# Hybrid decoder block: attention norms one block later, the last FFN channel blocks tile by tile, gates over four heads

### What is the reference?

```python
x = x + 0.5 * swiglu_ffn(rms_norm(x, g_ffn1), w_ffn1_in, w_ffn1_out)   # D 1024, D_FF 2816
h = rms_norm(x, g_mix)
rq, rk, rv, rg, dq, dk, dv, mq, gates = split(h @ w_in)                 # 13312 columns
ret = rms_norm(retention(rq, rk, rv)) * silu(rg)        # 4 heads, chunks of 128
dqn = rms_norm(dq per head and map, g_diff_q)           # 8 heads, 2 maps of 64
dkn = rms_norm(dk per head and map, g_diff_k)
a = softmax(q0 k0) - lam * softmax(q1 k1)               # causal
dif = rms_norm(a @ dv, g_diff_out) * (1 - lam_init)
mo = memory_attention(rms_norm(mq), rms_norm(mk), mv)   # 256 memory tokens
gt = sigmoid(gates)
y = gt[0] * (ret @ w_br_ret) + gt[1] * (dif @ w_br_diff) + gt[2] * (mo @ w_br_mem)
x = x + y @ w_o
x = x + 0.5 * swiglu_ffn(rms_norm(x, g_ffn2), w_ffn2_in, w_ffn2_out)
```

### What was edited?

In attention a norm matmul is issued after the projection pieces of the following block, the logarithm after the exponentials of that block, and the second function of ScalarE one block after that. VectorE copies a projection at the start of the following block. The projections ahead of the first block use four PSUM banks in place of two, and the scheduler starts a unit only where its bank is free. Gate projections move from head 7 alone to heads 4 to 7; two q and k units move from ahead of the first block into head 0. In both FFNs channel blocks 9 and 10 run tile by tile; the sums of squares and norms behind the first FFN get new places in its last units and in retention. In the output projection a norm of ScalarE comes one unit earlier. In the diff below, parts are left out.

```diff
@@ -90,7 +90,7 @@


 def ffn_cells(tag):
-    cells = [(b, t) for b in range(11) for t in range(NT)]
+    cells = [(b, t) for b in range(9) for t in range(NT)] + [(b, t) for t in range(NT) for b in (9, 10)]
     if tag == "f1":
         cells[0:8] = [(0, 0), (0, 1), (1, 0), (1, 1), (0, 2), (1, 2), (0, 3), (1, 3)]
     return cells
@@ -145,31 +145,54 @@

 def att_pre():

-    return [("dv", 0, c, 0) for c in range(16)] + [("qk", 0, t, w) for t in range(3) for w in (1, 0)]
+    dv = [("dv", 0, c, 0) for c in range(16)]
+    qk = [[("qk", 0, t, w) for w in (1, 0)] for t in range(2)]
+    return dv[:10] + qk[0] + dv[10:12] + qk[1] + dv[12:]
+
+
+def att_groups(h):
+
+    qk = [[("qk", h + 1, t, 1), ("qk", h + 1, t, 0)] for t in range(NT)] if h < 7 else []
+    if h == 0:
+        return [("qk", 0, t, w) for t in (2, 3) for w in (1, 0)] + sum(qk, [])
+    if h < 4:
+        lo, hi = ((0, 5), (5, 10), (10, 16))[h - 1]
+        dv = [("dv", 1, c, 0) for c in range(lo, hi)]
+        if h == 3:
+            return dv[:3] + qk[0] + dv[3:4] + qk[1] + dv[4:5] + qk[2] + dv[5:] + qk[3]
+        return qk[0] + dv[:1] + qk[1] + dv[1:3] + qk[2] + dv[3:4] + qk[3] + dv[4:]
+    gd = [("gd", j // 2, j % 2, 0) for j in range(8)]
+    if h == 7:
+        return gd[3:]
+    return qk[0] + qk[1] + gd[h - 4:h - 3] + qk[2] + qk[3]


 def att_fill():

-    fill = [[] for _ in range(NBLK)]
-    dv = deque(("dv", 1, c, 0) for c in range(16))
+
+    fill, end, order = [[] for _ in range(NBLK)], {}, []
     for h in range(8):
-        if h == 0:
-            todo = [("qk", 0, 3, 1), ("qk", 0, 3, 0)]
-        else:
-            todo = []
-        if h < 7:
-            for t in range(NT):
-                todo += [("qk", h + 1, t, 1), ("qk", h + 1, t, 0)]
-                for _ in range({1: (2, 1, 2, 1), 2: (1, 2, 1, 1), 3: (2, 1, 1, 1)}.get(h, (0,) * 4)[t]):
-                    if dv:
-                        todo.append(dv.popleft())
-        else:
-            todo = [("gd", i // 2, i % 2, 0) for i in range(8)]
-        halves = [(u, i) for u in todo for i in range(2)]
-        span = 17 if h < 7 else 15
-        for j, x in enumerate(halves):
-            fill[h * 18 + j * span // len(halves)].append(x)
-    return fill
+        todo = deque((u, i) for u in att_groups(h) for i in range(2))
+        n, given = len(todo), 0
+        for j in range(18):
+            b = h * 18 + j
+            goal = min(n, 2 * j + 2) if h == 0 and j < 4 else min(n, -(-n * (j + 1) // 18))
+            while todo and given < goal and len(fill[b]) < 2:
+                u, i = todo[0]
+                if i == 0:
+                    old = order[-2] if len(order) >= 2 else None
+                    if old is not None and old[0] == "qk" and end[old] > b - 2:
+                        break
+                    order.append(u)
+                else:
+                    before = [x for x in order if x[0] == "qk" and x != u][-2:]
+                    if u[0] == "qk" and len(before) == 2 and end[before[0]] > b - 2:
+                        break
+                    end[u] = b
+                fill[b].append(todo.popleft())
+                given += 1
+        assert not todo, h
+    return fill, end


 def loads(f1_b0):
@@ -592,6 +615,9 @@
     LATE = {(1, 0): 2, (0, 2): 3}
     LATE_H = {(1, 1): 2, (1, 2): 3}

+
+    MIX_ONES = {12: 0, 20: 1}
+
     def pe_warm(n):
         for i in range(n):
             mm = pe.matmul(bk(6), lhsT=uu[19][:, 0:128], rhs=uu[19][:, :], start=True, stop=True)
@@ -625,8 +651,8 @@
                 mm.then_inc(*fout.up(tag, b, t, c))
                 if final["out", b] == n:
                     done.note((tag, f"b{b}"), fout)
-                if tag == "f1" and b == 5 and c == 5 and t:
-                    pe_ones("mix", t - 1, 0)
+                if tag == "f1" and b == 5 and 8 * t + c in MIX_ONES:
+                    pe_ones("mix", MIX_ONES[8 * t + c], 0)
                 continue
             wt = w_of((tag, f"a{b}"))
             wide.append((c, half, bank, prev))
@@ -687,8 +713,8 @@
                     if late_sq:
                         act_mix_square(*late_sq)
                     late_sq = (t, c)
-                    if c == 6 and t:
-                        act_norm("mix", t - 1)
+                    if 8 * t + c - 1 in MIX_ONES:
+                        act_norm("mix", MIX_ONES[8 * t + c - 1])
                 continue
             if kind == "wide" and t == 0 and half == 0 and c == 0:
                 act.wait_ge(*sp_ld.at("x", 1, 0))
@@ -748,10 +774,10 @@
                 dve.scalar_tensor_tensor(out=x, in0=bk(bank), scalar=0.5, in1=x, op0=ALU.mult, op1=ALU.add)._wait_ge(
                     *fout.at(tag, b, t, c)).then_inc(*xadd.up(tag, b, t, c))
                 if tag == "f1" and b == 5:
-                    if c == 3 and t:
-                        dve_mix_sum(t - 1)
-                    if t >= 2:
-                        dve_h("mix", t - 2, c)
+                    if 8 * t + c + 2 in MIX_ONES:
+                        dve_mix_sum(MIX_ONES[8 * t + c + 2])
+                    if 14 <= 8 * t + c < 22:
+                        dve_h("mix", 0, 8 * t + c - 14)
                 continue
             if kind == "wide" and t == 0 and half == 0 and c == 0:
                 dve.wait_ge(*sp_ld.at("x", 1, 0))
...
@@ -940,8 +968,8 @@
         for u in range(NU):
             for i in range(12):
                 pe_ret_proj(u, i)
-                if u == 0 and i == 3:
-                    pe_ones("mix", 3, 0)
+                if u == 0 and i in (1, 6):
+                    pe_ones("mix", 2 if i == 1 else 3, 0)
                 if u and i == 0:
                     pe_ret_scores(u - 1)
                 if u and i in CHUNK_AFTER:
...
@@ -1037,16 +1067,13 @@

     def dve_ret():
         dve.wait_ge(*sp_ld.at("keep"))
-        late = [("sum", 3)] + [("h", 2, k) for k in range(KC)] + [("h", 3, k) for k in range(KC)]
         for u in range(NU):
             for i in range(12):
                 dve_ret_proj(u, i)
-                if u == 0 and i == 1:
-                    dve_mix_sum(3)
-                if u == 0 and i >= 4:
-                    dve_h("mix", 2, i - 4)
-                if u == 1 and i >= 4:
-                    dve_h("mix", 3, i - 4)
+                if u == 0 and i in (0, 4):
+                    dve_mix_sum(2 if i == 0 else 3)
+                if u < 3 and 2 <= i < 10:
+                    dve_h("mix", u + 1, i - 2)
                 if u and i == 0:
                     dve_ret_scores(u - 1)
                 if u and i in CHUNK_AFTER:
@@ -1503,10 +1530,19 @@
             dve_mem_out(NW - 1)


-    PRE, FILL = att_pre(), att_fill()
-    FORDER = [u for u in PRE] + [u for f in FILL for u, i in f if i == 1]
-    FBANK = {u: 6 + n % 2 for n, u in enumerate(FORDER)}
+    PRE, (FILL, FEND) = att_pre(), att_fill()
+
+    ENDED = {b: [u for u in FEND if FEND[u] == b] for b in range(-3, NBLK + 4)}
+    FORDER = PRE + list(FEND)
+    FBANK = {u: 4 + n % 4 for n, u in enumerate(PRE)}
+    FBANK.update((u, 6 + n % 2) for n, u in enumerate(FEND))
     QK = [u for u in FORDER if u[0] == "qk"]
+
+    def att_before(bank, u=None):
+
+        n = FORDER.index(u) if u else len(PRE)
+        had = [x for x in FORDER[:n] if FBANK[x] == bank]
+        return had[-1] if had else None

     def v4(g):
         return Vd[g][:, :].rearrange("p (c h e) -> p c h e", c=16, h=4)
@@ -1518,9 +1554,9 @@
     def pe_att_proj(u, half):
         kind, h, t, w = u
         out = bk(FBANK[u])
-        n = FORDER.index(u)
-        if half == 0 and n >= 2:
-            pe.wait_ge(*att_freed(FORDER[n - 2]))
+        old = att_before(FBANK[u], u)
+        if half == 0 and old is not None:
+            pe.wait_ge(*att_freed(old))
         if kind == "dv":
             wt = w_of(("dv", h))
         elif kind == "qk":
@@ -1592,6 +1628,8 @@
                     continue
                 if kt == 0 and (h or qt):
                     pe.wait_ge(*d_u.at(*((h, qt - 1) if qt else (h - 1, 7)), q))
+                elif kt == 0:
+                    pe.wait_ge(*att_freed(att_before(4 + q)))
                 for m in range(2):
                     first = kt == 0 and m == 0
                     last = diag and kk == q
@@ -1609,38 +1647,31 @@
         return d_pv.at(h, qt, 1) if p == qt else d_pv.at("pair", n)

     def pe_att():
-        owed = []
         for j, u in enumerate(PRE):
             for half in range(2):
                 pe_att_proj(u, half)
-            while owed and PRE.index(owed[0]) < j:
-                pe_att_norm(owed.pop(0))
-            if u[0] == "qk":
-                owed.append(u)
+            if j >= 2 and PRE[j - 2][0] == "qk":
+                pe_att_norm(PRE[j - 2])
         for b in range(NBLK + 1):
             if b < NBLK:
                 pe_att_scores(b)
-            fill = list(FILL[b]) if b < NBLK else []
-            norm, owed = owed, [u for u, half in fill if half == 1 and u[0] == "qk"]
-            early = []
```

(82 more changed lines are left out.)

### Where does the old version spend its time?

The page is one execution under the profiler, slowest core; times in us unless marked ns, Lnnn a source line. Parts: engine busy times, 40 slices in busy tenths (PEclk is TensorE's granted clock), DMA queues, the critical chain, the costliest instruction groups (busy, mean ns, idle before and its releaser), DMA issues.

```text
span 2507.5 us, 36765 instructions; the slowest of 8 cores (2499.6 to 2507.5 us)
## 1 busy us (share of the span) xinstructions
PE 2355.5 (94%) x13314; PEld 1129.4 (45%) x13314; DVE 1210.4 (48%) x2360; ACT 1022.6 (41%) x1693; POOL 139.9 (6%) x165
## 2 busy tenths in 40 slices
PE   8999999899999999999998788877789999999999
PEld 3444444344444444444443454544454444444444
DVE  5655554575454531124444455655555464433344
ACT  4211111366777782247312666766662231011110
POOL 0000000410000000000001111111100000000000
PEclk9999999999999999999999999999999999999999
DMA  8222222435142341340112001110023312021203
GB/s 221 51 38 38 41 49 40 125 72 82 30 85 49 66 74 39 67 85 10 25 34 51 8 10 19 36 25 10 10 43 103 101 26 51 18 51 34 51 18 135
DMA packets 86506, 132.85 MB, mean 53 GB/s; under 512 B 71616, under 2 KB 72000, under 8 KB 74816
## 3 DMA queue, kind: packets, MB, share of 16 engines
q0 software_dynamic: 10512, 75.50, 16.8%
q1 hardware_dynamic: 75824, 55.00, 8.3%
HBM read 172.43 MB, written 16.78 MB: 75 GB/s over the span
## 4 chain that ended last, share of the span: by engine, by line
PE 84%; DVE 7%; POOL 2%; issue 2%; ACT 2%; DMA 1%; SPq 0%; DVEq 0%; POOLq 0%; ACTq 0%
PE pw L645 24%; PE pw L623 11%; PE pw L1157 9%; PE pw L897 8%; PE pw L1134 6%; PE pw L895 4%; PE pw L1599 4%; PE pw L1536 4%; POOL nsq L1810 2%; PE pw L1368 2%; PE pw L1850 2%; PE pw L1532 2%; PE pw L1568 2%; DVE qraw L1695 1%; DMA RT<-rets 1%
## 5 line engine op out<-in xcount | busy, mean ns | idle before, releaser
L645 PE MATMUL pw<-hT,wbuf 128*128 128x512 bf16 x2816 | 653.4, 380 | 3.7 <-DVE hT L552 3.2
L645 PEld LDWEIGHTS pw<-hT,wbuf 128*128 128x128 bf16 x2816 | 275.7, 98 | 338.0 <-issue 7.8
L663 ACT ACTIVATE sgf<-pw 128x512 f32<-128x512 f32 x176 | 104.9, 597 | 730.2 <-PE pw L645 730.2
L623 PE MATMUL pw<-uu,wbuf 128*128 128x512 bf16 x1408 | 351.0, 382 | 9.1 <-DVE xT L748 9.1
L1665 ACT ACTIVATE ET<-pw 128x1024 bf16<-128x1024 f32 x224 | 220.3, 1021 | 76.1 <-PE pw L1568 76.0
L725 DVE TENSOR_TENSOR uu<-pw,sgf 128x512 bf16<-128x512 f32 x176 | 121.6, 692 | 242.8 <-PE pw L645 236.6
L897 PE MATMUL pw<-wbuf,hT 128*128 128x512 bf16 x1024 | 232.7, 381 | 4.0 <-DVE Tm L1010 4.0
L623 PEld LDWEIGHTS pw<-uu,wbuf 128*128 128x128 bf16 x1408 | 137.7, 98 | 178.8 <-issue 17.5
L1599 PE MATMUL pw<-Vd,ET 128*128 128x129 bf16 x2176 | 167.5, 224 | 11.5 <-DVE dU L1713 10.4
L748 DVE SCALAR_TENSOR_TENSOR xT<-pw,xT 128x512 f32<-128x512 f32 x192 | 130.3, 688 | 96.1 <-PE pw L623 93.3
L1134 PE MATMUL pw<-hT,wbuf 128*128 128x512 bf16 x704 | 166.3, 379 | 0.0
(11 more groups left out here) (169 smaller groups left out, 2767.2 us busy)
## 6 DMA issues: line engine op xcount, KB each, us to landing
wbuf<-w_in POOLq DMA_DIRECT2D x26, 1024.0 KB, 10.3
wbuf<-w_ffn_in POOLq DMA_DIRECT2D x21, 1024.0 KB, 9.8
wbuf<-w_ffn_out POOLq DMA_DIRECT2D x10, 1024.0 KB, 9.1
xT<-x SPq DMA_DIRECT2D x8, 1024.0 KB, 13.1
xs<-xT SPq DMA_DIRECT2D x4, 2048.0 KB, 8.2
wbuf<-w_br_ret POOLq DMA_DIRECT2D x4, 1024.0 KB, 8.9
wbuf<-w_mem_kv POOLq DMA_DIRECT2D x4, 1024.0 KB, 9.2
x2l<-xs SPq DMA_DIRECT2D x2, 2048.0 KB, 15.7
```

What stands on the lines that cost most here:

```text
L623: mm = pe.matmul(bk(bank), lhsT=wt[:, r * 1024 + c * 128:r * 1024 + (c + 1) * 128], rhs=uu[uu_slot(*u)][:, :], start=r == 0, stop=r == len ...
L645: mm = pe.matmul(bk(bank_), lhsT=wt[:, o:o + 128], rhs=hs(t, k), start=k == 0, stop=k == KC - 1)
L663: act.activation(out=sgf[g % 3][:, :], in_=bk(bank), func=AF.Silu)._wait_ge(*fin.at(tag, b, t, j, 0)).then_inc(*silu.up(tag, b, t, j))
```

### How fast was the old version?

| | |
|---|---|
| median of three runs | 2512.17 us (2511.57 to 2513.93) |
| the profiled execution | 2508.65 us |
| span of its slowest core | 2507.5 us |
| TensorE matmul busy | 2355.5 us, 94% |
| VectorE busy | 1210.4 us, 48% |
| ScalarE busy | 1022.6 us, 41% |
| GpSimd busy | 139.9 us, 6% |
| mean granted clock of that core | 0.986 |
| chain that ended last, share of TensorE | 84% |

### What did the forecast say?

TensorE, busy for 94% of the span, was taken to bound the kernel, so only its waits count. Gains of 60 + 9 + 7 + 2 = 78 us take 2512 to 2434 us, between 2414 and 2464.

### What happened to the run time?

Change in run time: -3.4%.

The changed kernel takes 2424.2 us in the median (2423.88 to 2432.47), the kernel before 2511.87 us; the ratio is 0.966 (95% interval 0.9637 to 0.9682). That is 87.7 us less, where the prediction had 78 us less, 2434 us, and a range of 2414 to 2464 us.

The account below looks back on a forecast made before the run.

Parts of the forecast that it names:

- Its picture of the two places: In attention: the norm stood right behind the projection; the change puts a whole block of other TensorE work between them.
- Attention, 60 us forecast: Attention part: the norm's 77.5 us of waits for GpSimd's square, less about 18 of new waits, gives 60 us gained.
- about 18 us of new waits: In attention: waits on ScalarE and on evictions grow, above all in heads 4 to 7, taking back about 18 us.
- The granted clock, 2 us forecast: TensorE's clock, 0.93 in a stretch with the most waits, should rise a little, gaining 2 us.
- The first FFN's end, 9 us forecast: First FFN's end: output units and sums no longer bunch; about 9 of 13 us of waits (9.1 and 4.0) go.
- The output projection, 7 us forecast: Output projection: moving the norm one unit earlier takes away about 7 of 8.5 us of waits.
- ScalarE as the next limit: Attention: ScalarE's share rises to about 80%; rival: the logarithm delays exponentials, about 2520 us; slower was given 0.02.

### Why was the prediction right, and which terms were off?

The main cause of the gain is the place of one matmul. TensorE issues in order, and the matmul that sums the squares of a projected q or k tile (the norm) stood so early in its list that GpSimd's square was not ready: 77.5 us of waiting in 55 waits. Moved behind the other product with V and the next projection pieces it waits 17.2 us. With that place alone put back in the changed kernel, the wait was 82.8 us and the time 2497.6 us instead of 2424.2; with that place alone changed in the old kernel, the wait was 10.6 us and the time 2468.6 us instead of about 2510. The prediction named this cause, and its time (2434 us, 78 us gained) was 10 us from the measured 2424.2 us (87.7 us gained).

Its picture of the two places was too coarse. The norm did not stand right behind the projection before: the scores and one product with V, 1.1 us of work in the block read closely, were already between. And the change put not a whole block between them but the second product with V and the pieces, so that the norm comes about 3 us behind the projection.

- **Attention, 60 us forecast, 60.3 us measured** (the changed kernel with attention alone as before took 2484.5 us). That these agree is luck: two terms were off against each other. The forecast took the 77.5 us of the norm's wait less about 18 us of new waits, so it let the whole wait go; 17.2 us stayed. It had set the new place against copy plus square alone, 1.7 us, and had left out VectorE's queue: in the longest wait that is left the copy starts 3.06 us after the projection, behind pieces of an output tile and a multiply. The waits that were to grow did, by nearly the forecast sum: evictions (VectorE's copies that free the PSUM banks of the products with V) from 10.4 to 22.2 us, scores for exponentials from 8.2 to 12.9 us, 16.5 us together; another wait, of 3.9 us for norm banks, went. So the waits in attention fell by 77.5 - 17.2 - 16.5 + 3.9 = 47.7 us, not 60. The rest is the clock: nearly the same 4480 matmuls were busy for 443.2 us there instead of 457.1, 13.9 us less.
- **The granted clock, 2 us forecast.** This is the mis-sized term. The same 13314 matmuls took 20.3 us less in all (2355.5 to 2335.2 us), 13.9 us of it in attention, where the clock was 0.95 in three successive stretches of about 64 us and is 0.97 to 1.00 in the same work now. It follows the waits: with the norm back at its old place and nothing else changed, the clock in that work fell to 0.90 to 0.92 and all matmuls took 23.1 us longer. A matmul of 512 columns lasts 379 ns in most records and up to 635 ns in the slow spells; there the granted clock is 0.50, the lower of the two levels, 1.2 instead of 2.4 GHz. The Trainium skill says in "TensorE: Matmul & The Clock Gate", Part 1, that the clock is gated by how busy the engine has lately been and falls to half rate after idleness; the traces here agree, with 1.00 in long stretches without waits and 0.90 to 0.95 in stretches of attention with waits of up to 3.7 us.
- **The first FFN's end, 9 us forecast.** Retention starts 16.7 us earlier on the same core (first projection at 489.1 instead of 505.8 us), since the waits for sums and mixing norms are gone, and the clock did not fall there (0.80 between 475 and 500 us before, 1.00 in the last 14 us of the FFN now). Of these 3.4 us are given back in retention, where TensorE now waits 4.1 us once for ScalarE: there, the last squares of a mixing tile, each after 1.04 us of waiting for a sum of GpSimd, and one of the moved norms stand ahead of the eviction of V. Some 13 us stay. That chain is read from the trace; no run took it away.
- **The output projection, 7 us forecast.** It shrank by 12.3 us (from 73.6 to 61.3 us between its first and last matmul): all of the 8.5 us of waits, and the clock from 0.95 to 1.00 in that stage. The two smaller parts with attention as before gained 26 us together, against 16 in the forecast.
- **ScalarE as the next limit.** The prediction feared that the logarithm would hold the exponentials back and turn the gain around. It did not: ScalarE's busy share rose from 68% to 73% of the 144 blocks, where the forecast had about 80%, and the scores wait 12.9 us for it. The split of the norm's two functions into two pauses does most of that: in one pause the scores wait 35.0 us, close to the 37.9 us of the old kernel with only the later norm, which has one pause too. Evictions and norm wait 11.7 us less then, so the time is only 7 to 14 us higher.
- **The other parts of the attention change.** The later norm alone brought 41 of attention's 60 us in the old kernel. If the parts added up, the second pause would take 7 to 14 of the other 19 us and leave 5 to 12 us for filling, PSUM banks and VectorE's order, which no run separates. They do not simply add up: all of them without the later norm took 2497.6 us, 13 us more than attention wholly as before. The gates over four heads do nothing measurable (2426.9 us with all of them in head 7).

### What carries over to other kernels?

In a list that an engine works off in order, what matters is how much independent work stands between an operation and its late input: count copy, square and the queue of the engines that do them, not their durations alone, and put the dependent operation so far behind that this queue fits in, here at the end of the next block. A wait of the matmul engine removed can be worth more than its microseconds where waits have lowered its clock: here 64 us less idle time came with 20 us less matmul time, so compare the granted clock and the busy time of the same matmuls, not only the waits. When a wait is moved off one engine, look at which wait ends last next (here the evictions and the exponentials), and give the following engine its work in short pieces; here that was worth 7 to 14 us. A change of several parts can rest on one of them: here the others without it made the kernel slower.

### What did the runs show of the hardware?

Short waits cost more clock than expected. No wait for the square was longer than 3.7 us, yet TensorE, busy for 49 of 65 us, had a clock of 0.95 over whole heads, and in 25 us within them 0.86. One fall, read closely in the trace before:

```profile
1713.46 0.59 PE L1551 MATMUL pw<-nsq,cbf_sb 128*128 128x512 bf16 x1 [3.39 <-POOL nsq L1810]
...
1714.70 1.91 PE L1536 MATMUL pw<-hT,wbuf 128*128 128x512 bf16 x4
```

From 1712 to 1718 us, around the end of a wait of 3.39 us, the granted clock was 0.50, and four projection matmuls took 1.91 us instead of 1.03. In the changed kernel, busy for 47.8 of 58 us and with no wait in attention longer than 2.1 us, TensorE had 1.00 over two such stretches. The old kernel with only the later norm had 1.00 over the 473 us of its blocks on a core where TensorE stood idle for 74 of them, in waits of at most 2.0 us. The place of one matmul in the list, with the square ready or not, moved 23 us of matmul time through the clock.
